# Convolution weights split on GpSimd in quarters, and an eight-deep row ring, in a two-layer decoder trunk

**Profile.** One profiled execution on the slowest core, in us unless ns is written; L12 is line 12 of the kernel. 1 busy time (PEld: TensorE's weight loads), 2 busy tenths in 40 slices (PEclk: granted clock), 3 DMA queues, 4 the chain that ended last, 5 costly groups with the idle time before them and its releaser, 6 DMA issues. The chain is left out here.

```text
span 2254.4 us, 33558 instructions
## 1 busy us (share of the span) xinstructions
PE 1766.8 (78%) x10436; PEld 1522.7 (68%) x10437; DVE 1147.0 (51%) x2305; ACT 880.0 (39%) x1894; POOL 528.6 (23%) x706
## 2 busy tenths in 40 slices
PE   6977999989969936874488689999897898288720
PEld 5867888878857735774368678878786676277610
DVE  2133666554643255783442457656445432657824
ACT  2122777443431123662231256755343211146512
POOL 1131011221321103441323201013124111144412
PEclk9988999987978867998689899999688888599965
DMA  5364151210142136994945610221011321578667
GB/s 162 94 203 144 38 187 49 86 48 1 57 158 87 73 122 221 288 297 161 208 114 169 214 57 20 86 85 39 29 57 52 137 93 66 157 247 281 219 171 183
DMA packets 183346, 290.81 MB, mean 129 GB/s; under 512 B 14128, under 2 KB 128816, under 8 KB 183104
## 3 DMA queue, kind: packets, MB, share of 16 engines
q1 hardware_dynamic: 154704, 189.39, 26.1%
q0 software_dynamic: 12384, 45.09, 7.8%
q10 hardware_dynamic: 16128, 54.66, 6.4%
HBM read 199.79 MB, written 96.67 MB: 132 GB/s over the span
## 5 line engine op out<-in xcount | busy, mean ns | idle before, releaser
L910 PE MATMUL ps<-act_hi,cw_lo 128*128 128x346 f32 (+1 forms) x576 | 202.8, 352 | 1.9 <-DVE cw_lo L1303 1.9
L916 PE MATMUL ps<-act_hi,cw_hi 128*128 128x346 f32 (+1 forms) x576 | 195.3, 339 | 0.0
L913 PE MATMUL ps<-act_lo,cw_hi 128*128 128x346 f32 (+1 forms) x576 | 194.7, 338 | 0.0
L245 PE MATMUL ps<-qk 64*128 64x512 f32 (+15 forms) x1080 | 139.5, 368 | 11.5 <-ACT zs L1201 7.6
L1484 DVE TENSOR_REDUCE df_stat<-ps 16x1 f32<-16x16 f32 (+8 forms) x144 | 100.7, 700 | 89.3 <-PE ps L1029 89.0
L237 PE MATMUL ps<-wo_hi,mix_lo 128*128 128x512 f32 x288 | 128.2, 445 | 16.3 <-DVE wo_lo L639 14.3
L1244 ACT ACTIVATE prob<-ps,df_stat 16x16 f32<-16x16 f32 (+8 forms) x144 | 100.1, 697 | 101.1 <-DVE df_stat L1488 100.8
L237 PE MATMUL ps<-act_hi,w_lo 128*128 128x346 f32 (+1 forms) x384 | 130.6, 340 | 1.8 <-ACTq L1103 1.8
L237 PE MATMUL ps<-gu_hi,xt_lo 128*128 x416 | 123.0, 296 | 11.5 <-DVE xt_lo L2161 7.1
L1058 PE MATMUL ps<-v_rows,a_t 128*128 128x64 f32 (+2 forms) x720 | 112.7, 300 | 19.4 <-issue 16.6
L238 PE MATMUL ps<-act_lo,w_hi 128*128 128x346 f32 (+1 forms) x384 | 126.6, 330 | 0.0
(11 more groups left out here) (263 smaller groups left out, 4562.5 us busy)
## 6 DMA issues: line engine op xcount, KB each, us to landing
y_slots<-y_out ACTq DMA_DIRECT2D x52, 512.0 KB, 3.5
e_raw<-in_w_gate_dram SPq DMA_DIRECT2D x32, 512.0 KB, 4.7
e_raw<-in_w_up_dram SPq DMA_DIRECT2D x32, 512.0 KB, 6.0
e_raw<-in_w_down_dram SPq DMA_DIRECT2D x32, 512.0 KB, 5.9
c_raw<-in_w_in_dram SPq DMA_DIRECT2D x24, 512.0 KB, 5.5
conv_w_parts<-cw_hi SPq DMA_DIRECT2D x20, 512.0 KB, 2.6
conv_w_parts<-cw_lo SPq DMA_DIRECT2D x20, 512.0 KB, 4.4
cw_hi<-conv_w_parts SPq DMA_DIRECT2D x20, 512.0 KB, 3.7
```

What stands on the lines that cost most here:

```text
L245: last = [pe.matmul(out, stats[stat], movs[mov], start=first, stop=final) for out, stats, movs in sides]
L910: pe.matmul(ps[:, bank, 0:c1 - c0], cw_lo[c % 2][:, k, :], act_hi[:, k, c0:c1], start=k == 0, stop=False)
L913: pe.matmul(ps[:, bank, 0:c1 - c0], cw_hi[c % 2][:, k, :], act_lo[:, k, c0:c1], start=False, stop=False)
L916: last = pe.matmul(ps[:, bank, 0:c1 - c0], cw_hi[c % 2][:, k, :], act_hi[:, k, c0:c1], start=False, stop=k == KD - 1)
```

**Old kernel.**

| what | us |
|---|---|
| median of three runs | 2253.68 (2252.72 to 2258.03) |
| the profiled execution's own time | 2256.08 |
| its span | 2254.4 |
| PE busy | 1766.8 (78%) |
| DVE busy | 1147.0 (51%) |
| ACT busy | 880.0 (39%) |
| POOL busy | 528.6 (23%) |
| mean granted clock of TensorE | 0.865 of full |

**Task.**

```python
D_MODEL, SEQ, DEPTH, N_META = 1024, 1024, 2, 16
for l in range(DEPTH):
    proj = h @ w_in[l]                      # 3072 columns, the last 1536 feed the convolution
    ...
    y_sb = stick_breaking_attention(sq, sk, sv)
    y_diff = differential_attention(dq, dk, dv, ..., cos, sin)
    y_conv = gate_b * causal_depthwise_conv3(gate_c * ch)
    mix = concatenate([y_sb, y_diff, y_conv], axis=-1) @ w_out[l]
    h = layer_norm(ALPHA * h + mix, ln1_g[l], ln1_b[l])
    ffn = grouped_moe(h, ...)
    h = layer_norm(ALPHA * h + ffn, ln2_g[l], ln2_b[l])
return h[:, BLOCK:]
```

**Modification.** The parts of the convolution weights are no longer made by ScalarE and VectorE during the projections, and no longer stored and loaded again. GpSimd splits each tile in four quarters (a copy and a subtraction each): two tiles after the query and key weights, the others among the attention steps, when the filler has used up a buffer. The ring `acc` has eight buffers. To make room the cosine and sine tables and `c_raw` move, the rings `sp`, `sp_hi`, `sp_lo` go from six to five buffers and `wt` from three to two.

```diff
+ACC_N = 8
-CONV_AT = [[0], [1, 2], [3], [4, 5], [6], [7, 8], [9], [10, 11]]
...
-                        for n in CONV_AT[a]:
-                            if n < CONV_W_TILES - 2:
-                                store_conv_w(n)
-                            if n + 1 < CONV_W_TILES:
-                                load_conv_w(n + 1)
...
+                    load_conv_w(0)
+                    load_conv_w(1)
...
+                    def conv_w_quarter(c, q):
+                        part = (slice(None), slice(2 * q, 2 * q + 2))
+                        if q == 0:
+                            wait_apart(pool, c_loaded, 16 * (c + 1), pool_passed)
+                            if c >= 2:
+                                wait_apart(pool, conv_acc, (c - 1) * CHUNK_N, pool_passed)
+                        pool.tensor_copy(cw_hi[c % 2][part], c_raw[part]).then_inc(c_hi_ready, 1)
+                        wait_apart(pool, c_hi_ready, 4 * c + q + 1, pool_passed)
+                        pool.tensor_tensor(cw_lo[c % 2][part], c_raw[part], f32(cw_hi[c % 2][part]), ALU.subtract) \
+                            .then_inc(c_lo_ready, 1)
...
+                    def splits_due(ends, slot, first, behind):
+                        for q in range(4):
+                            for g in chunks_due(ends, slot, first, behind + q // 2):
+                                c, k = divmod(g, CHUNK_N)
+                                if k == CHUNK_N - 1 and c + 2 < CONV_W_TILES:
+                                    conv_w_quarter(c + 2, q)
...
-                    for u in range(U):
-                        head_norm(u)
+                    for u in range(U + 5):
+                        splits_due(DF_FILL, u, SB_CHUNKS, 2)
+                        if u >= 5:
+                            head_norm(u - 5)
...
-                        for n in CONV_AT[a]:
-                            conv_w_high(n)
...
-                        for n in CONV_AT[a]:
-                            conv_w_low(n)
...
-                            if b >= 4:
-                                act.wait_ge(tri_done, b - 3)
+                            if b >= 3:
+                                act.wait_ge(tri_done, b - 2)
...
-                            if b >= 3:
-                                dve.wait_ge(pv_done, b - 2)
+                            if b >= 2:
+                                dve.wait_ge(pv_done, b - 1)
...
-                for n in range(4):
+                for n in range(ACC_N):
                     sp_.dma_start(acc[n][:], h1a_dram[n * P:(n + 1) * P, :]).then_inc(h_in[n], 16)
...
-                    if n + 4 < XT:
-                        sp_.wait_ge(f_scaled, n + 1)
-                        sp_.dma_start(acc[n % 4][:], h1a_dram[(n + 4) * P:(n + 5) * P, :]).then_inc(h_in[n % 4], 16)
```

More of the change, by code:

```diff
@@ L171 @@
 UNITS = [(pr, i, hh) for pr in range(2) for i in (DIFF_ROWS if pr == 0 else DIFF_ROWS[::-1]) for hh in range(2)]
+ACC_N = 8
 QK_TILES = [SB_Q, SB_K, DF_Q, DF_K, DF_Q + 1, DF_K + 1, SB_Q + 1, SB_K + 1]
-CONV_AT = [[0], [1, 2], [3], [4, 5], [6], [7, 8], [9], [10, 11]]
 V_TILES = [SB_V, SB_V + 1, DF_V, DF_V + 1]
 CONV_W_TILES = 3 * CONV_TILES
-SPLIT_ORDER = list(range(2, CONV_W_TILES)) + [0, 1]
 CONV_SB = CONV_W_TILES // 2
@@ L328, in build_trunk @@
         w_lo = [t.put(f"w_lo{i}", [P, KD, P], F32R) for i in range(2)]
-        c_raw = t.put("c_raw", [P, KD, P], F32)
+        rope_a = [t.put(n, [P, TOK], F32) for n in ("cos_t", "sin_t", "rot_a")]
         wv_hi = Map(nc, qk1_at, qk0_at).put("wv_hi", [P, KD, 512], F32R)
         wv_lo = Map(nc, after_qk, end).put("wv_lo", [P, KD, 512], F32R)
[L332 to L335, removed]
+        c_raw_at = y_at - KD * P * 4
+        c_raw = Map(nc, c_raw_at, y_at).put("c_raw", [P, KD, P], F32)
+        cos_t, sin_t, rot_a = rope_a
+        t = Map(nc, after_qk, c_raw_at)
         rot_b = t.put("rot_b", [P, TOK], F32)
         rope_f = t.put("rope_f", [P, TOK], F32)
+        t = Map(nc, y_at, end)
         rope_hi = t.put("rope_hi", [P, TOK], F32R)
@@ L343, in build_trunk @@
         zs = [t.put(f"zs{i}", [P, 512], F32) for i in range(6)]
+        sp_hi = [t.put("sp_hi0", [P, 512], F32R)]
         sp_at = t.at
-        sp = [t.put(f"sp{i}", [P, 512], F32) for i in range(6)]
+        sp = [t.put(f"sp{i}", [P, 512], F32) for i in range(5)]
         t.at = sp_at
-        sp_lo = [t.put(f"sp_lo{i}", [P, 512], F32R) for i in range(6)]
-        t = Map(nc, after_qk, y_at + TILES * 256 * 4)
-        sp_hi = [t.put(f"sp_hi{i}", [P, 512], F32R) for i in range(6)]
+        sp_lo = [t.put(f"sp_lo{i}", [P, 512], F32R) for i in range(5)]
+        t = Map(nc, after_qk, c_raw_at)
         ez = [t.put(f"ez{i}", [P, 512], F32) for i in range(2)]
-        wt = [t.put(f"wt{i}", [P, 512], F32) for i in range(3)]
+        wt = [t.put(f"wt{i}", [P, 512], F32) for i in range(2)]
+        t = Map(nc, y_at, y_at + TILES * 256 * 4)
+        sp_hi += [t.put(f"sp_hi{i}", [P, 512], F32R) for i in range(1, 5)]
         t = Map(nc, after_gates, qk1_at)
@@ L358, in build_trunk @@
         head_ms = [t.put(f"head_ms{u}", [P, 4], F32) for u in range(2)]
-        t = Map(nc, after_qk, y_at)
+        t = Map(nc, after_qk, c_raw_at)
         a_t = [t.put(f"a_t{u}", [P, TILES, P], F32) for u in range(2)]
@@ L379, in build_trunk @@
                      Map(nc, after_qk + 2 * D * 4, y_at).put("h1_scaled1", [P, D], F32)]
-        t = Map(nc, acc_at, before_gates)
-        acc = [t.put(f"acc{i}", [P, D], F32) for i in range(4)]
+        acc = []
+        for first, last in ((acc_at, before_gates), (qk1_at - 2 * D * 4 - 64, qk1_at),
+                            (after_qk + (KD * 512 + D) * 4, end)):
+            t = Map(nc, first, last)
+            while len(acc) < ACC_N and t.at + D * 4 <= last:
+                acc.append(t.put(f"acc{len(acc)}", [P, D], F32))
+        assert len(acc) == ACC_N
         ln2_gt = Map(nc, qk0_at + 3 * D * 4, after_qk).put("ln2_gt", [P, D], F32)
@@ L423, in build_trunk @@
         pre = {n: ctx.enter_context(nc.semaphore("pre_" + n)) for n in ("const", "small", "vec", "h_saved", "y_filled")}
-        x_in = [ctx.enter_context(nc.semaphore(f"x_in{i}")) for i in range(4)]
+        x_in = [ctx.enter_context(nc.semaphore(f"x_in{i}")) for i in range(ACC_N)]
         wv_loaded = [ctx.enter_context(nc.semaphore(f"wv_loaded{i}")) for i in range(4)]
@@ L456, in _ @@
                     load_v_raw(sp_, 0, v)
-                for n in range(2, 4):
+                for n in range(2, ACC_N):
                     sp_.dma_start(acc[n][:], x[0, n * P:(n + 1) * P, :]).then_inc(x_in[n], 16)
@@ L480, in gather_first @@
         def gather_first(pool, n):
-            wait_apart(pool, h_in[n % 4], 16 * (n // 4 + 1), pool_passed)
-            pool.indirect_dma_start(acc[n % 4][:], None, y_dram, bass.IndirectOffsetOnAxis(
-                ap=slot_u[:, 0, n:n + 1], axis=0), compute_op=ALU.add).then_inc(ya_in[n % 4], 16)
+            wait_apart(pool, h_in[n % ACC_N], 16 * (n // ACC_N + 1), pool_passed)
+            pool.indirect_dma_start(acc[n % ACC_N][:], None, y_dram, bass.IndirectOffsetOnAxis(
+                ap=slot_u[:, 0, n:n + 1], axis=0), compute_op=ALU.add).then_inc(ya_in[n % ACC_N], 16)
         def gather_second(pool, n):
-            wait_apart(pool, ya_in[n % 4], 16 * (n // 4 + 1), pool_passed)
-            pool.indirect_dma_start(acc[n % 4][:], None, y_dram, bass.IndirectOffsetOnAxis(
-                ap=slot_u[:, 1, n:n + 1], axis=0), compute_op=ALU.add).then_inc(yb_in[n % 4], 16)
+            wait_apart(pool, ya_in[n % ACC_N], 16 * (n // ACC_N + 1), pool_passed)
+            pool.indirect_dma_start(acc[n % ACC_N][:], None, y_dram, bass.IndirectOffsetOnAxis(
+                ap=slot_u[:, 1, n:n + 1], axis=0), compute_op=ALU.add).then_inc(yb_in[n % ACC_N], 16)
         def gathers_of(pool, tiles):
@@ L500, in row_statistics @@
         def row_statistics(dve, link, n):
-            rows_in, st = acc[n % 4], f_stat[n % 3]
-            dve.wait_ge(yb_in[n % 4], 16 * (n // 4 + 1))
+            rows_in, st = acc[n % ACC_N], f_stat[n % 3]
+            dve.wait_ge(yb_in[n % ACC_N], 16 * (n // ACC_N + 1))
             if n >= 3:
@@ L523, in scale_rows @@
                     act.wait_ge(f_trans, 2 * (n - 3) + 2)
-            act.activation(nrm[n % 3][:], acc[n % 4][:], ACT.Identity, bias=st[:, 15:16], scale=st[:, 14:15]) \
+            act.activation(nrm[n % 3][:], acc[n % ACC_N][:], ACT.Identity, bias=st[:, 15:16], scale=st[:, 14:15]) \
                 .then_inc(f_scaled, 1)
@@ L540, in sem @@
                 return s
-            h_in = [sem(f"h_in{i}") for i in range(4)]
-            ya_in = [sem(f"ya_in{i}") for i in range(4)]
-            yb_in = [sem(f"yb_in{i}") for i in range(4)]
+            h_in = [sem(f"h_in{i}") for i in range(ACC_N)]
+            ya_in = [sem(f"ya_in{i}") for i in range(ACC_N)]
+            yb_in = [sem(f"yb_in{i}") for i in range(ACC_N)]
             f_saved = [sem(f"f_saved{i}") for i in range(3)]
```

(82 more changed lines are left out.)

18 lines of the change are left out of this document (2 added, 16 removed).

**Estimate beforehand.** It took projections and attention as TensorE-bound, the closing stretch as bound by its load-and-gather chain near DMA's limit. Sum: 2253.7 - 30 - 14 - 18 + 7 = 2199 us; predicted 2200, range 2178 to 2230 us.

**Outcome.** New time over old: 0.9667, so faster.

The changed kernel takes 2177.72 us (median of 4 runs, 2166.20 to 2188.01) against 2253.20 us before (4 runs, 2245.53 to 2258.03): a ratio of 0.9667 with a 95% interval of 0.9606 to 0.9727, or 75 us less. The profiled execution is one of the quicker ones: its span is 2170.6 us against 2254.4.

What follows compares the result with a forecast made beforehand.

Steps and rivals of the forecast that it cites:

- three places of gain: Query and key projections, closing normalization and boundary of the layers: forecast gains of 30, 14 and about 18 us.
- 15 us a layer for the projections: Query and key projections: TensorE's 19.8 us idle ahead of rotations goes, except about 1 us per rotary tile; 30 us in all.
- 14 us in the closing normalization: Closing normalization: eight buffers start all loads at once, gathers go two in flight, last second gather some 14 us earlier.
- 18 us at the boundary of the layers: Boundary of the layers: TensorE works 64 of 125 us, waiting for the same gather chain; nine tiles give about 18 us.
- 7 us was forecast: attention: Stick-breaking attention: GpSimd's quarters may delay a mask, two weight buffers make VectorE wait; 3 to 4 us lost a layer.
- the round trip to DRAM: Stores and reloads of convolution weight parts: the saved DRAM round trip lies off the path; no gain counted.
- The way to the other side: Attention: two-deep ring couples VectorE and TensorE, 0.7 us lost in 120 steps, 84 us, about 2276 us; slower chance 0.04.

**Why the prediction was right in its direction and low in its size.**

The prediction was 2200 us, with a range of 2178 to 2230; 2177.7 us was measured, 0.3 us under the low end. It named the right three places of gain and the right sign in each, but a gain of 54 us where 75 us came. Between the two profiled executions, 83.8 us apart, the two terms that missed most are the projections (30 us forecast, 53.6 measured) and attention (a loss of 7 us forecast, none measured).

**The main cause of the outcome** is that the single raw buffer for convolution weights made ScalarE and VectorE wait in the middle of their queues, and TensorE's rotations with them. In the kernel before, TensorE idled 19.8 us in layer 0's query and key projections ahead of rotations, and the stage took 129.5 us. With the splits moved to GpSimd the wait is 0.6 us and the stage 103.2 us; in layer 1 it went from 131.0 to 103.7 us. Those 53.6 us are nearly two thirds of the 83.8 us between the two profiled executions. With the splits left where they were and only the repeated loads taken out, the wait was 4.1 us and the stages 109.8 and 107.9 us; with the old amount of DMA traffic put into the changed kernel the stages stayed at 104.2 and 104.7 us. So it was chiefly the wait for loads in the queues, not the traffic by itself; for 4 to 7 us of the 26 to 27 it was the rest, the work of the splits among it. The prediction had the place and the wait (TensorE behind VectorE's product, VectorE behind the splits) but took the splits as a whole, without the loads that they waited for.

**Step that failed: 15 us a layer for the projections.** The step took the 19.8 us of idle time less about 1 us for each of four rotary tiles. It measured 26.3 and 27.3 us. Two things were missing. First, nearly nothing of the wait stays (0.6 us in all), as VectorE now stands ready when the rotation ends; nor was the wait spread over four tiles, for three gaps of 4.45, 7.71 and 7.22 us made up nearly all of it. That is 19.2 us of idle time gone instead of 15. Second, the step counted only idle time, and a gap of TensorE here is paid for again after it, in slower matmuls. In windows of 5 us of the kernel before, the granted clock is 1.00 until TensorE stops for the first gap, then 0.69 and 0.62, and 1.00 again after that; around the other two gaps it falls to 0.58 and to 0.50. At the low point the matmuls of 346 columns start 0.29 us apart instead of 0.16, at the lower of the two levels, 1.2 instead of 2.4 GHz. Over the stage the same matmuls were busy for 106.8 us at a clock of 0.91 before and 100.5 us at 1.00 after: another 6.3 us. The rest of the 26.3 us is shorter idle time of other kinds. The Trainium skill (TensorE: Matmul & The Clock Gate, Part 1: The HAM clock gate) states that the array's default is the throttled rate and that activity releases it. The trace agrees: 0.62 in the window in which TensorE took up work after the first gap, 1.00 in the next.

**Right in its mechanism: 14 us in the closing normalization.** It measured 14.8 us, and with only the ring put back to four buffers 14.6 of them were gone. The step said that without reloads two gathers would be in flight all the time, at 5.9 us a tile, and that the last second gather would start some 14 us earlier. It starts 58.0 us into the stretch instead of 72.9, and from one second gather to the next it takes 6.1 us on average instead of 8.3. Over the seven steps between eight tiles, 5.9 instead of 8.3 us would have given 17 us, so the 14 does not follow from the 5.9; that it came within 1 us of the 14.8 is in part luck. The remark that DMA was near its limit was borne out: the share rose from 0.82 to 0.91 over the stretch, and the gathers of the chain took 8.1 to 10.8 us instead of 6.7 to 10.0.

**Nearly right: 18 us at the boundary of the layers.** It measured 15.8 us, of which a ring of four buffers in the otherwise changed kernel took back 15.7. Nine tiles at the closing stretch's 14 us for eight would have been 15.8 us; the prediction gives no reason for 18.

**No net loss where 7 us was forecast: attention.** The prediction charged 3 to 4 us a layer to the coupling by the two-deep ring and to GpSimd's quarters together. Stick-breaking attention did become longer: from the first convolution matmul to the last weighted sum it took 200.1 and 201.2 us in the two layers instead of 194.3 and 197.3. With the short rings alone the kernel took 2254.7 us, the same as before, and TensorE waited 4.2 us for masks; with the quarters on GpSimd it waited 15.9 us. Of these, 6.92 us is one gap: the last mask stood behind a quarter that waited 4.50 us for its load into the single raw buffer (in layer 1 a gap of 8.08 us, with 5.68 us for the load). So TensorE's added wait comes with the quarters, and its largest single gap behind one that waited for a load. The quarters with the long rings were not run, so a share of the two-deep ring in it is not ruled out; with the short rings alone this part was 1.4 and 3.2 us longer, at a lower clock and without more idle time. The differential attention that follows was 4.3 and 5.5 us shorter (224.6 and 227.1 instead of 228.9 and 232.6), which about cancels it: attention as a whole went from 423.2 to 424.7 and from 429.9 to 428.3 us. The differential part had a granted clock of 0.87 and 0.85 before and 0.89 and 0.88 after, and, in the changed kernel with four row buffers, 0.87 and 0.91 for 229.4 and 222.9 us of the same work. What moves its clock was not found, and these few us are not put down to the change.

**Not foreseen: 3.3 us lost at the start.** The ring of eight puts four more row loads into the opening block, whose last issue on SyncE then ends at 18.7 instead of 14.1 us, and TensorE's first matmul starts at 19.3 instead of 14.7 us. With four buffers it starts at 14.0 us.

**Right: the round trip to DRAM was off the path.** With 20 stores and 10 raw loads a layer put into the changed kernel's projection stages, which no engine waited for, these stages grew by at most 1.0 us. The reloads during attention were not put back, but in the trace before TensorE never waited for one.

The way to the other side that was named, 0.7 us lost in each of 120 steps of attention, did not happen: with the short rings alone the coupling showed as 5.5 and 6.6 us of VectorE's idle time in the two layers, while TensorE's idle time did not grow.

**What to carry to other kernels.**

When work is moved into an engine's queue as filler, ask what its instructions wait for, not only what they cost: 31 us of splits (18.7 on VectorE and 12.7 on ScalarE) in two half-idle queues held up TensorE by 19.8 us in layer 0, because several of them waited for a load of 5 us or more into a single buffer. Price a wait of TensorE with what its clock loses afterwards, here about a third on top of the idle time. And look for filler's new neighbours where it goes: on GpSimd the quarters, 1.4 us each, delay masks, and the one that still waits for a load holds TensorE up for 6.9 and 8.1 us. Taking that load out of the way of the last mask is the next thing to try; it was not tried here.

**What the runs showed of the hardware that was not expected.**

- The granted clock of the projections did not react to DMA: it was 1.00 at a DMA share of 0.31 and at one of 0.74, and 0.91 at 0.59 where TensorE had its idle gaps. A gap of 4.45 us was followed by a window with a clock of 0.62 in spite of TensorE's 5.00 us of busy time in 5.
- The gathers that add into a row buffer took 6.7 to 10.0 us on the closing chain with four buffers and 8.1 to 10.8 us with eight, at 196 and 235 GB/s. The deeper ring gets more tiles through (6.1 instead of 8.3 us a tile) though the single gather is not faster.
- An issue on SyncE is not always short where many loads stand ahead of it. That of the small router bias, the last of the opening block, took 1.70 us behind two row loads and 4.58 us behind six, against 0.43 us in both for the one ahead of it. These 2.9 us and the 1.9 us for issuing four more row loads account for the later start of TensorE, 4.6 us. Why this one issue is the long one is not shown.
